# Rotating three quarters of the index queries on Pool instead of VectorE, with a new order of the plan's threads

### Which function is being tuned?

```python
TOPK_MAX, Q_BLOCK, POOL_WINDOWS = 256, 128, (2, 4, 8, 16)
def swiglu(h, w1, w3, w2):
    return (jax.nn.silu(h @ w1) * (h @ w3)) @ w2

for l in range(DEPTH):                                   # DEPTH is 1; x is (8, 2048, 1024) float32
    x = x + 0.5 * swiglu(rms_norm(x, ffn1_norm[l]), ffn1_w1[l], ffn1_w3[l], ffn1_w2[l])   # D_FF 2816
    h = rms_norm(x, mix_norm[l])
    z = h @ w_in[l]
    q, k, v, qi, ki, wi, u, g_attn, g_pool = jnp.split(z, SPLIT_POINTS, axis=-1)
    q = apply_rope(rms_norm(q.reshape(B, S, N_HEADS, HEAD_DIM), q_norm[l]), cos_h, sin_h)  # 8 heads of 64
    k = apply_rope(rms_norm(k, k_norm[l]), cos, sin)
    qi = apply_rope(qi.reshape(B, S, IDX_HEADS, IDX_DIM), cos_h, sin_h)                   # 8 heads of 64
    ki = apply_rope(ki, cos, sin)
    # score[t,s] = sum_h wi[t,h] relu(qi[t,h].ki[s]); top 256 causal keys kept; softmax attention over them
    y_attn = dsa_attention(q, k, v, qi, ki, wi, topk)
    y_pool = multiscale_pool(u, pool_w[l], pool_b[l], pool_scale[l])
    merged = (jax.nn.sigmoid(g_attn) * (y_attn @ proj_attn[l])
              + jax.nn.sigmoid(g_pool) * (y_pool @ proj_pool[l]))
    x = x + merged @ w_out[l]
    x = x + 0.5 * swiglu(rms_norm(x, ffn2_norm[l]), ffn2_w1[l], ffn2_w3[l], ffn2_w2[l])
```

### Which lines change?

The rotation `i1` of the second, third and fourth tile of every chunk of four moves from VectorE to Pool, and the first tile of a chunk stays on VectorE. The formulas and the buffers are the same. The semaphore that counts rotated tiles is renamed, since two engines now raise it. In the planner the threads stand in another order, with other `yields`, another `SLACK` and another `BONUS` table. The steps of a thread, the weights and their order of loading are unchanged. The diff, cut where it only renames the semaphore:

```diff
@@ -73,9 +73,9 @@
 
     done = {}
     MM = 0.22
-    SLACK = 0.3
-
-    BONUS = {"d": 1.5, "i0": 3.0, "lw": 3.0, "mx": -1.5, "q0": -0.7}
+    SLACK = 0.4
+
+    BONUS = {"br": 1.5, "d": 1.5, "fin": -0.7, "gp": -0.7, "i0": 0.7, "i2": 3.0, "lm": 1.5, "lw": 3.0, "mk": 3.0, "mx": -1.5, "pa": -0.7, "q0": -0.7, "q3": 3.0}
 
     def load_fw(i, read=None):
         return [("pe",) + read] if read else [], ("lw", i), [("pool", 0.55)], None
@@ -167,8 +167,9 @@
                 t = 4 * c + tl
                 need = [("lm", LOAD_AT[2, c]), ("kt", c)] + ([("i2", t - 1)] if tl else [])
                 yield need, ("i0", t), [("pe", 8 * MM), ("act", 0.6)], ((1, RING), 1)
-                yield [("i0", t)], ("i1", t, 0), [("dve", 1.75)], None
-                yield [("i1", t, 0)], ("i1", t, 1), [("dve", 1.0)], None
+                eng = "pool" if tl else "dve"
+                yield [("i0", t)], ("i1", t, 0), [(eng, 2.75 if tl else 1.75)], None
+                yield [("i1", t, 0)], ("i1", t, 1), [(eng, 1.5 if tl else 1.0)], None
                 yield [("i1", t, 1)] + ([("tile", t - Q_RING)] if t >= Q_RING else []), ("i2", t), [("pe", 0.35), ("act", 0.6)], ((1, RING), 1)
             yield from next_mix(1, c, ("i0", 4 * c + 3))
             yield from next_mix(2, c, ("i0", 4 * c + 3))
@@ -307,9 +308,9 @@
                 yield from next_mix(27 + d // 2, 3, ("ga", m))
 
     done["xl", 0] = 12.0
-    makers = [mix_q, mix_pool, merge_early, ffn_norm, ffn, search, mix_in, attend_qk, merge, scores, attend_pv, mask_turn]
-
-    yields = [0.0, 0.0, 0.0, 0.0, 0.3, 0.1, 0.0, 0.0, 0.0, 0.0, 0.1, 0.1]
+    makers = [mix_q, mix_pool, ffn_norm, ffn, search, merge, mix_in, attend_qk, merge_early, scores, mask_turn, attend_pv]
+
+    yields = [0.3, 0.0, 0.0, 0.3, 0.1, 0.0, 0.0, 0.0, 0.0, 0.0, 0.1, 0.1]
...
-                    e.wait_ge(v_qir, t + 1)
+                    e.wait_ge(q_roped, t + 1)
...
                         if t:
-                            e.wait_ge(v_qir, t)
+                            e.wait_ge(q_roped, t)
...
-                        e.tensor_tensor(out=r8[:, :, 1, :], in0=a8[:, :, 1, :], in1=b8[:, :, 1, :], op=ALU.add).then_inc(v_qir, 1)
+                        e.tensor_tensor(out=r8[:, :, 1, :], in0=a8[:, :, 1, :], in1=b8[:, :, 1, :], op=ALU.add).then_inc(q_roped, 1)
...
+                elif kind == "i1":
+                    t = step[1]
+                    z8, a8, b8, r8 = (v.rearrange("p (h k i) -> p h k i", h=8, k=2) for v in (zi, ia, ib, qir))
+                    cb = cosT[:, t, :].unsqueeze(1).unsqueeze(1).to_broadcast([128, 8, 2, 32])
+                    sb = sinT[:, t, :].unsqueeze(1).to_broadcast([128, 8, 32])
+                    if step[2] == 0:
+                        e.wait_ge(a_zi, t + 1)
+                        e.wait_ge(q_roped, t)
+                        e.tensor_tensor(out=a8, in0=z8, in1=cb, op=ALU.mult)
+                        e.tensor_tensor(out=b8[:, :, 0, :], in0=z8[:, :, 1, :], in1=sb, op=ALU.mult)
+                        e.tensor_tensor(out=b8[:, :, 1, :], in0=z8[:, :, 0, :], in1=sb, op=ALU.mult).then_inc(g_c, 1)
+                        c += 1
+                        roped["qi"] = c
+                    else:
+                        e.wait_ge(g_c, roped["qi"])
+                        e.tensor_tensor(out=r8[:, :, 0, :], in0=a8[:, :, 0, :], in1=b8[:, :, 0, :], op=ALU.subtract)
+                        e.tensor_tensor(out=r8[:, :, 1, :], in0=a8[:, :, 1, :], in1=b8[:, :, 1, :], op=ALU.add).then_inc(q_roped, 1)
...
```

More of the change, by code:

```diff
@@ L642, in build_nc @@
         v_fa, v_fss, v_fh, v_u, v_g, v_res = sem("v_ffn_sum"), sem("v_ffn_sumsq"), sem("v_ffn_hT"), sem("v_silu"), sem("v_gT"), sem("v_residual")
-        v_mss, v_mt, v_ssk, v_kk, v_qir, v_ssq, v_qr, v_pl = (sem(n) for n in ("v_mix_sumsq", "v_mix_hT", "v_ssk", "v_kk", "v_qi_roped", "v_ssq", "v_qr", "v_pooled"))
+        v_mss, v_mt, v_ssk, v_kk, q_roped, v_ssq, v_qr, v_pl = (sem(n) for n in ("v_mix_sumsq", "v_mix_hT", "v_ssk", "v_kk", "qi_roped", "v_ssq", "v_qr", "v_pooled"))
         v_s, v_mid, v_mk, v_pt, v_ya = sem("v_score"), sem("v_mid"), sem("v_mask"), sem("v_probs"), sem("v_yaT")
@@ L1076, in scalar @@
                         if m % 8 == 0:
-                            e.wait_ge(v_qir, m // 2 + 8)
+                            e.wait_ge(q_roped, m // 2 + 8)
                         if m >= 1:
@@ L1083, in scalar @@
                     elif m == 28:
-                        e.wait_ge(v_qir, 16)
+                        e.wait_ge(q_roped, 16)
                         e.wait_ge(g_qa, 16)
```

### What did one profiled run look like?

How to read it: one execution, slowest core, us unless ns; L and a number is a source line. 1 busy time by engine, 2 the same in 40 slices (tenths; PEclk the granted TensorE clock), 3 DMA queues, 4 the chain that set the end, 5 groups by cost and what they waited for, 6 DMA issues and landing times.

```text
span 1689.6 us, 26057 instructions; the slowest of 8 cores (1677.4 to 1689.6 us)
## 1 busy us (share of the span) xinstructions
PE 1512.3 (90%) x7128; PEld 646.2 (38%) x7128; DVE 1060.5 (63%) x1668; ACT 956.4 (57%) x1759; POOL 540.6 (32%) x689
## 2 busy tenths in 40 slices
PE   3988888898999989889998999889887899996999
PEld 1433433343434434333343344333333343333344
DVE  2412478758767776887787757997858756642221
ACT  1121356654766876565778875678785857741110
POOL 1133354434523434634234122452203411005110
PEclk9999999999999999999999999999997999998899
DMA  5999957796879778469984777487774596675697
GB/s 111 149 181 175 186 98 119 121 196 113 139 119 154 137 127 162 75 120 165 178 145 77 127 149 132 74 129 121 134 137 94 87 146 111 99 132 119 104 151 157
DMA packets 63068, 221.71 MB, mean 131 GB/s; under 512 B 7120, under 2 KB 7376, under 8 KB 62928
## 3 DMA queue, kind: packets, MB, share of 16 engines
q0 software_dynamic: 53424, 186.34, 68.2%
q1 hardware_dynamic: 9504, 33.70, 5.9%
HBM read 389.55 MB, written 16.78 MB: 240 GB/s over the span
## 4 chain that ended last, share of the span: by engine, by line
PE 42%; ACT 18%; DVE 18%; issue 12%; DMA 5%; POOL 3%; DVEq 1%; ACTq 1%; SPq 0%; POOLq 0%
PE pp L736 10%; PE pp L720 9%; PE pp L708 9%; ACT maskb L1046 8%; PE pp L881 4%; DVE sc L1326 4%; DVE maskb L1360 3%; ACT R L1037 2%; PE pp L868 2%; DMA fw<-ffn_up 2%; POOL nacc L1484 2%; DMA xs<-x 2%; PE pp L903 2%; ACT sm L1048 2%; DMA fw<-ffn_down 2%
## 5 line engine op out<-in xcount | busy, mean ns | idle before, releaser
L708 PE MATMUL pp<-hT,fw 128*128 128x512 bf16 x1408 | 351.9, 387 | 28.4 <-DVE hT L1172 11.9
L720 PE MATMUL pp<-hT,fw 128*128 128x512 bf16 x1408 | 351.2, 387 | 0.5 <-DVE th L1176 0.4
L736 PE MATMUL pp<-gT,fw 128*128 128x512 bf16 x1408 | 331.5, 386 | 14.7 <-DMA fw<-ffn_down 9.4
L1451 POOL DMA_DIRECT2D fw<-ffn_up x176 | 98.2, 558 | 475.3 <-PE pp L720 390.6
L1037 ACT ACTIVATE R<-pp,wabs 128x512 f32<-128x512 f32 (+3 forms) x320 | 187.4, 622 | 93.7 <-DVE sc L1326 57.7
L1326 DVE SCALAR_TENSOR_TENSOR sc<-R,wsgn,sc 128x512 f32<-128x512 f32 (+3 forms) x280 | 220.9, 805 | 24.6 <-ACT R L1037 11.5
L1046 ACT ACTIVATE maskb<-sc,sm 128x384 bf16<-128x384 f32 (+13 forms) x154 | 201.3, 1307 | 57.0 <-DVE sm L1366 53.1
L708 PEld LDWEIGHTS pp<-hT,fw 128*128 128x128 bf16 x1408 | 131.4, 99 | 198.7 <-issue 59.1
L736 PEld LDWEIGHTS pp<-gT,fw 128*128 128x128 bf16 x1408 | 134.1, 99 | 186.4 <-issue 41.8
L720 PEld LDWEIGHTS pp<-hT,fw 128*128 128x128 bf16 x1408 | 134.1, 99 | 169.0 <-issue 27.8
L956 ACT ACTIVATE th<-pp 128x512 f32<-128x512 f32 x118 | 70.1, 594 | 169.5 <-PE pp L708 169.1
(11 more groups left out here) (184 smaller groups left out, 2053.9 us busy)
## 6 DMA issues: line engine op xcount, KB each, us to landing
fw<-ffn_up POOLq DMA_DIRECT2D x176, 512.0 KB, 6.4
fw<-ffn_down POOLq DMA_DIRECT2D x88, 512.0 KB, 6.5
mw<-mix_w POOLq DMA_DIRECT2D x46, 512.0 KB, 7.5
mw<-mix_w POOLq DMA_DIRECT2D x56, 384.0 KB, 6.5
xs<-x SPq DMA_DIRECT2D x32, 512.0 KB, 11.1
x<-xs SPq DMA_DIRECT2D x16, 512.0 KB, 7.0
out<-xs SPq DMA_DIRECT2D x16, 512.0 KB, 5.9
mw<-mix_w POOLq DMA_DIRECT2D x4, 400.0 KB, 5.1
```

Source lines behind the costliest of these rows:

```text
L708: mm = e.matmul(bank(b), lhsT=wv[:, c, :], rhs=hT[:, c, :], start=c == 0, stop=c == 7)
L720: mm = e.matmul(bank(b), lhsT=wv[:, c, :], rhs=hT[:, c, :], start=c == 0, stop=c == 7)
L736: mm = e.matmul(bank(b), lhsT=fslot[i % FW_SLOTS][:, q % 16 * 128:q % 16 * 128 + 128], rhs=gT[:, f, :], start=f == 0, stop=f == 21)
L1451: e.dma_start(out=fslot[i % FW_SLOTS], in_=up_d[k][:, 2048 * j:2048 * j + 2048]).then_inc(d_fw[i % FW_SLOTS], 16)
```

### How long did it take before?

| | |
|---|---|
| time, median of 3 runs | 1693.28 us (1692.3 to 1693.89) |
| profiled execution: its time, span of its slowest core | 1691.2 us, 1689.6 us |
| spans of the eight cores | 1677.4 to 1689.6 us |
| TensorE busy | 1512.3 us (90% of the span), 7128 matmuls |
| VectorE busy | 1060.5 us (63%) |
| ScalarE busy | 956.4 us (57%) |
| Pool busy | 540.6 us (32%), 689 instructions, issues of transfers among them |
| mean granted TensorE clock of the slowest core | 0.970 of full speed |

### What was expected?

TensorE's idle time, about 178 of 1690 us, was taken as the bound. 12 us off through VectorE and 5 us back through Pool made about 7 us off net; predicted 1686 us, between 1671 and 1702 us.

### What happened to the run time?

Run time went up by 2.4%.

The changed kernel takes 1734.91 us (median of 4 runs, 1732.1 to 1736.52) against 1693.59 us for the kernel before in the same session. The ratio is 1.0235, with a 95% interval of 1.0222 to 1.0248: slower by some 40 us, outside the range of the prediction and on the other side. The cores of a die run slower at a lower granted clock in some executions, so all ratios leave these out, and where a kernel had such executions its profiled execution's time stands beside the ratio in place of the median.

The account below looks back on a forecast made before the run.

Parts of the forecast that it names:

- What bounds the kernel: TensorE, busy 1512 of 1690 us: about 178 us idle to win or lose, with waits chained over VectorE and ScalarE, 18% each.
- The relief of VectorE: Index-query rotations: 12 of 16 leave VectorE, about 41 us of its work, worth 12 us of gain.
- VectorE's share of the chain: Chain of waits on VectorE: 304 us of its 1060 us busy time, 29%, used to price the 41 us.
- The cost on Pool: The 12 rotations arriving on Pool: some 59 us of work there, an estimate, costing 5 us back.
- Pool's share of the chain: Chain of waits on Pool: 51 of its 541 us busy time, 9%, used to price the arriving rotations.
- 6.4 us of old wait: TensorE's whole wait for the old rotation, from which what the move itself uncovers was taken to be small.
- The new order: Threads, bonuses and slack rearranging all five engines' queues: several microseconds in either direction, priced by no row, widening the range.
- The way named to the other side: Pool's queue puts rotations or sums before weight loads; TensorE waits a few microseconds at several of 264 loads: 1702 us.

### Why was the prediction wrong?

The change cost some 40 us (ratio 1.0235) where 7 us of gain had been forecast, and it has two causes of about equal size. One is the move of 12 rotations from VectorE to Pool: done alone, in the exact order of the kernel before, it makes the kernel slower by 1.47% (1.27 to 1.67%), some 25 us. The other is the new order of the steps: kept exactly, but with the rotations put back on VectorE, it is slower by 1.18% (1.00 to 1.35%), some 20 us. Together they are a little less than their sum.

**What bounds the kernel** was said to be TensorE's idle time of 178 us, in chains that run over VectorE and ScalarE. For the change as a whole that held in the main: 39.0 us of the 45.2 us by which the profiled span grew are TensorE's idle time, and the waits that grew most are those for score evictions (26.9 to 45.5 us), the softmax (8.9 to 16.7 us) and the finished attention (0.4 to 11.3 us). What it left out is TensorE's clock. With the 12 rotations moved alone, in the order of before, the same 7128 matmuls took 1519.2 us instead of 1507.4 us (means over the six cores whose trace holds every matmul), because TensorE spent 130 us instead of 94 us at the lower of its two clock levels; that is nearly half of the 25 us by which the span grew.

**The relief of VectorE** was forecast as 41 us of work, worth 12 us by VectorE's share of the chain (29% of its busy time). The number came out right: with the 12 rotations reduced to two tiny products on Pool and everything else in its place, the kernel is faster by 0.78% (0.53 to 1.03%), some 13 us. This is an upper bound, because those products are also done sooner than VectorE's rotation was, and some 5 of the 14 us by which the mean span fell are TensorE's busy time at a higher clock, so the agreement does not bear out the share as a method. But the relief was reckoned as if VectorE got it and kept it. Of the 55.3 us of all 16 rotations on VectorE, 17.6 us were held time, that is, time over the usual length of an instruction of the same form, all of it beside Pool arithmetic; their undisturbed length is 37.8 us, 28 us for the 12. With real rotations on Pool, VectorE's other instructions are held for 96.2 us instead of 63.1 us, and VectorE's busy time is 1060.7 us, what it was before the move. The row that gave it away was already there: the product by the cosines had a mean of 898 ns and a median of 692 ns, with one instance of 3.34 us beside three Pool rotation instructions. The line in the trace of before (ns, shortest/median/longest):

```profile
L1269 DVE TENSOR_TENSOR scr<-scr,cosT x16: 683/692/3342, 209.9 to 1095.1; 128x512 f32<-128x512 f32 x16
```

**The cost on Pool** was forecast as 59 us of work there, priced by Pool's share of the chain at 5 us. The work was right, 57.2 us. The price is the step that failed: in place of 5 us, work on Pool cost 38 us in the order of before (ratios of 0.9922 to 1.0147), for two reasons. Time on Pool without large operands, as powers of a few numbers in place of the rotations, 49.7 us in all, costs 1.3% over the kernel with tiny products there, some 22 us, and TensorE then waits 18.1 us instead of 2.4 us right before the transposes of the index queries. The order of TensorE's steps is fixed, so a rotation that ends later stops the feed-forward behind it too. The prediction read from 6.4 us of old wait that "what the move itself uncovers is small"; an old wait bounds what can be won, and not what a longer chain can lose. The real rotations cost another 16 us over the powers, with the 30 us more in which they hold VectorE; TensorE's waits for VectorE and ScalarE grow by 14 us. A part of both costs is the lower clock (9.5 and 7.4 us of TensorE's busy time).

This split holds for the order of before. In the new order, where the move costs 20 us, TensorE's direct wait for the moved rotations is only 1.1 us; there its waits for VectorE and ScalarE grew by 13 us and those for weights by 5 us. A share of the chain before could price neither, since Pool was hardly on it (3% of the span): the work that was added made a chain that was not there to be read.

The trace shows what is held. Score updates, whose vector inputs both lie in SBUF, have a median of 0.75 us and a longest of 6.46 us in the changed kernel. The gating product of the feed-forward, with one input in PSUM, has a median of 687 ns and a longest of 690 ns over 122 instances, 19 of which overlap Pool's large operations:

```profile
L1327 DVE SCALAR_TENSOR_TENSOR sc<-R,wsgn,sc x280: 339/747/6456, 225.8 to 1346.1; 128x512 f32<-128x512 f32 x100, 128x128 f32<-128x128 f32 x14, 128x384 f32<-128x384 f32 x14, 128x256 f32<-128x256 f32 x12
...
L1186 DVE SCALAR_TENSOR_TENSOR gT<-th,pp x122: 628/687/690, 38.5 to 1691.3; 128x512 bf16<-128x512 f32 x122
```

The Trainium skill, in "SBUF — State Buffer", section "Who interferes with whom", says that a VectorE instruction with two SBUF inputs contends with a Pool instruction that reads SBUF, and that one with at most one SBUF input, outside the two-port performance modes, does not. The trace agrees with that for Pool's large operands, by the numbers just given; beside the powers of a few numbers, which read SBUF too, none of the 69 such VectorE instructions that overlapped nothing else on Pool lasted more than 1.2 times its usual length.

**The new order** was said to be worth "several microseconds in either direction, which no row prices". It was worth 20 us against, which alone is more than the whole half range on the slow side, and here the clock has hardly a part (2 us of TensorE's busy time). Its cost stands in the same waits: 40.1 us for score evictions and 14.9 us for the softmax with the rotations on VectorE, while held time did not grow (58.8 us). So the new order's own cost is not holding; which steps it brings too late was not traced. The new settings are not worse in every case. With the rotations planned on Pool, a fresh plan with the old settings gave an order slower still (ratio 1.031, against 1.0235 for the new ones), while with rotations on VectorE the new ones were slower by 1.24%. So the laid-out orders differ by some 13 to 28 us on the chip at one and the same placement (ratios of 1.0147, 1.0235 and 1.031 with the rotations on Pool, 1 and 1.0118 on VectorE). Which of the four settings makes the new order slower was not tried.

**The way named to the other side**, weight loads late behind rotations in Pool's queue, was a small part, some 5 us: TensorE's waits for weights went from 18.5 to 23.7 us, while neither the move alone (18.6 us) nor the new order alone (18.3 us) raised them. The 16 us of half range on the slow side could not hold two causes of 20 us each.

### What carries over to other kernels?

Before moving elementwise work from VectorE to Pool, look at the spread of VectorE's instructions that read two SBUF operands: where a mean stands well above its median, look at what Pool ran beside the long ones. If it was arithmetic on large operands, more of it may take from VectorE again what the move gave; here 28 us of relief met 33 us of new holding. Price a longer chain by where its consumer stands in the fixed order, not by the old engine's idle time. And when a change carries a re-laid order along with a mechanism, treat the order as a change of its own, worth 0.7 to 1.6 per cent between the orders tried here, and time the two apart with the order kept.

### What did the runs show of the hardware?

A VectorE instruction was held not for one Pool instruction but across a back-to-back run of them: 6.46 us for one score update beside six Pool instructions from 731.73 to 736.93 us, although by the trace it had started 0.12 us before the first of them. Pool's length alone does not hold VectorE: powers of 3 to 8 numbers a partition, 49.7 us in all, left VectorE's held time at 65.8 us, near the 63.1 us of the kernel before. And putting rotations back on VectorE in the changed order raised VectorE's clean work by 28 us but shortened the kernel by 20 us, with VectorE's busy time going down, from 1053.2 to 1045.6 us. TensorE's clock followed its waits: in the order of before, with the 12 rotations gone, on VectorE, replaced by powers on Pool, and on Pool, TensorE's idle time was 166, 175, 180 and 188 us and its time at the lower of the two clock levels 85, 94, 109 and 130 us.
